# Hybrid attention and retention block on 8 cores: an eleventh weight buffer, row tiles taken whole, low parts of rows shared out anew

## The chip, the cores and the metric

The kernel runs on the 8 cores of one Trainium2 chip. Each core computes one chunk of 64 of the 512 frames, with all the weights; the cores exchange nothing. The metric is the device time of the slowest core in microseconds (us). Engines are named as in the profile: PE is TensorE, DVE is VectorE, ACT is ScalarE, POOL is GpSimd and SP is SyncE, whose queue issues all DMA transfers.

## The reference

```python
def reference(x, meta_tokens, norm_mix_pre, w_in, attn_sinks, w_out, norm_mix_post,
              norm_ffn_pre, w_up, w_down, norm_ffn_post):
    h = jnp.concatenate([pad, meta, x], axis=1)          # 48 pad, 16 meta, 512 frames, 1024 wide
    a = _rmsnorm(h, norm_mix_pre[layer])
    proj = a @ w_in[layer]
    q_a, k_a, v_a, q_r, k_r, v_r, g_r, gate_a, gate_r = jnp.split(proj, SPLIT_OFFSETS, axis=-1)
    o_a = _window_attention_with_sinks(q_a, k_a, v_a, attn_sinks[layer])
    o_r = _retention(q_r, k_r, v_r, g_r)
    mixed = jax.nn.sigmoid(gate_a) * o_a + jax.nn.sigmoid(gate_r) * o_r
    h = h + _rmsnorm(mixed @ w_out[layer], norm_mix_post[layer])
    f = _rmsnorm(h, norm_ffn_pre[layer])
    f = jnp.square(jax.nn.relu(f @ w_up[layer])) @ w_down[layer]
    h = h + _rmsnorm(f, norm_ffn_post[layer])
    return h[:, CHUNK:]
```

All in float32. Attention looks at a window of two chunks and the meta tokens; retention looks at all frames before, with rotated queries and keys and a decay per head.

## The kernel before

Each core loads the rows that it needs as four tiles of 128 rows x 1024 (`rows`): its own chunk with the one before it, and 384 older rows. All weights, 66 slots of 128 x 2048 float32 (1.049 MB), stream through SBUF once, in the order of a table `STEPS`; a slot holds two steps. The steps are the four key heads of retention (`K`, two steps each), its queries (`qr`), the keys and values of attention (`kv`), its queries (`qa`), the gates (`g`, `ga`, `gr`), the values of retention (`v`), the output projection (`wo`), the way up (`up`) and down (`dn`) of the MLP.

**Buffers.** A ring of `RAW` places (10) holds the slots; extra places join the ring when memory comes free: one of `raw_hi` when the last key head is done, two of `raw_krot` when the retention scores are, five of `raw_late` when the mixer's output is turned. SP issues the loads in order. Each waits until the last tenant of its place is used up (`step_done`), and what stands behind it in the queue waits too.

**Two parts of a number.** For the keys (and `kv`) each operand is split into a rounded high part and a low part, the rest. ACT makes the high part (`w_hi`, `xw_hi`), DVE the low part (`w_lo`, `xw_lo`), in place of the raw weights, and PE runs three products for each: high with high, high with low, low with high. In the retention stage the rows are split likewise (`r_hi` by ACT, `rows_low` by DVE and POOL).

**The start.** PE turns the row tiles (eight blocks of 128 x 128 each, `turn_rows`), DVE weighs them with the norm's weights (`weigh`) into `krot`, ACT rounds them (`xw_hi_part`), DVE takes the low parts (`xw_lo_part`). Weighing and rounding go by halves of a tile. PE turns tiles 0 and 1, runs the first sixteen key products of the first half of the keys (`key_product`, in two pieces), then turns tiles 2 and 3 and runs the others (`first_keys`).

**The middle.** Behind the last key head DVE rotates it (`k_products`), adds the mask to the attention scores (`softmax_mask`, line 719), takes the maximum and the bias of the exponential (lines 725 and 728), packs a low part (line 746), takes the low parts of row tiles 2 and 3 (line 742) and weighs the retention scores with the decay (`weaken`, line 752). PE waits with the turning of these scores (line 975) for all four pieces of `weaken`. POOL ends the rotation (lines 405 and 407), clears two buffers (432, 434) and takes the low parts of row tiles 0 and 1 (line 418). The products of the state (`ret_rows`, from line 986) need all low parts.

Of the kernel before, what the change touches and what calls it, by code (L numbers as in the profile page):

```python
# [33 lines left out]
RAW = 10  # L34
# [52 lines left out]
WARM_START, WARM_MIX, WARM_SUM, WARM_RESIDUAL = 0, 0, 0, 0  # L87
# [3 lines left out]
def hybrid_block(nc, small, w_first, x_rows, meta_rows, post_in, weights, cos_sin_in, decay_in, mask_in, out):  # L91
    ctx = ExitStack()
    with ctx:
# [19 lines left out]
        warm = keep("warm", [P, P])  # L113
# [35 lines left out]
        q_nat = m_buf("q_nat", [P, COLS])  # L149
        kv_nat = m_buf("kv_nat", [P, COLS])  # L150
# [47 lines left out]
        th_a = l_buf("th_a", [P, COLS])  # L198
# [10 lines left out]
        small_landed, turned, first_hi = sem("small_landed"), sem("turned"), sem("first_hi")  # L209
# [125 lines left out]
        def _(sp):  # L335
# [41 lines left out]
        def _(pool):  # L377
# [6 lines left out]
            def own_columns():  # L384

                pool.wait_ge(xw_ready, 2)
                nc.gpsimd.tensor_copy(xo[:], xw32(0)[:, :, OWN]).then_inc(xo_ready, 1)
# [47 lines left out]
            rows_lo(0)  # L435
            rows_lo(1)
# [11 lines left out]
        def _(act):  # L448
# [21 lines left out]
            def xw_hi_part(i, a):  # L470
                f = slice(4 * a, 4 * a + 4)
                act.wait_ge(xw_ready, 2 * i + a + 1)
                nc.scalar.activation(xw_hi[:, f, ctx_cols(i)], xw32(i)[:, f, :], ACT.Copy).then_inc(xw_hi_ready, 1)

            def first_weights(a):
                act.wait_ge(*arrival(0))
                c = slice(512 * a, 512 * a + 512)
                nc.scalar.activation(hi_of(0)[:, c], raw_of(0)[:, c], ACT.Copy).then_inc(hi_ready if a else first_hi, 1)  # L478
# [138 lines left out]
            xw_hi_part(0, 0)  # L617
            xw_hi_part(0, 1)
            xw_hi_part(1, 0)
            first_weights(0)  # L620
            xw_hi_part(1, 1)
            first_weights(1)
            done[0] = 1
            split_until(2)
            for i in range(2, 4):
                for a in range(2):
                    xw_hi_part(i, a)
# [33 lines left out]
        def _(dve):  # L661
# [9 lines left out]
            def weigh(i, a):  # L671
                f = slice(4 * a, 4 * a + 4)
                dve.wait_ge(turned, 2 * i + a + 1)
# [160 lines left out]
            for i in range(2):  # L834
                for a in range(2):
                    weigh(i, a)
# [6 lines left out]
            for a in range(2):  # L843
                weigh(2, a)
# [532 lines left out]
```

## Time and profile before

| what | value |
|---|---|
| time of three runs | 240.24, 241.94 and 245.57 us, median 241.94 |
| time of the profiled execution | 240.07 us |
| its span on the slowest core (core 2) | 238.5 us (the cores: 234.9 to 238.5) |
| PE, DVE, ACT, POOL busy on core 2 | 214.1, 71.5, 57.1, 31.6 us |
| moved by DMA | 73.19 MB, on average 307 GB/s over the span |

A span runs from the first to the last instruction of a core; the time is that of the whole execution. PE is busy 90% of the span and the DMA queue has packets under way for 90.8% of it, so neither share alone tells what bounds the kernel; the stages have to be looked at one by one.

### The profile page before, as it was taken

To read this page: it belongs to the slowest core of one execution; us is meant where nothing else is said; L and a number is where in the kernel's file an instruction comes from. 1 tells how busy PE (TensorE), PEld (TensorE's weight loads), DVE (VectorE), ACT (ScalarE), POOL (GpSimd) and SP (SyncE) were. 2 spreads that over 40 slices of the span, in tenths; PEclk is the share of its full clock that TensorE was granted. 3 is DMA by queue.
4 is the path that set the end of the run, shared out by engine and by line. 5 is a ranking of instruction groups with operands and counts; after the bars stand their busy time and mean duration, and the time that the engine had idled before them with its cause. 6 is when DMAs were issued, how large, how long until landed. Compare 5 with 4: busy or idle time off the path is not lost.

```text
span 238.5 us, 3864 instructions; the slowest of 8 cores (234.9 to 238.5 us)
## 1 busy us (share of the span) xinstructions
PE 214.1 (90%) x1482; PEld 139.9 (59%) x1482; DVE 71.5 (30%) x115; ACT 57.1 (24%) x114; POOL 31.6 (13%) x45
## 2 busy tenths in 40 slices
PE   5779999999999999979999999999999999666481
PEld 1579959689753795434878775643333366444350
DVE  0379090444580204696002023133221130000003
ACT  2544153021348315464003221111111010000001
POOL 1100063143143102910000000000000000000000
PEclk9999999999999999997999999999999999999999
DMA  5999999999999981999999799999999999999941
GB/s 107 305 319 331 349 338 349 316 336 349 339 320 261 299 323 38 306 305 341 339 346 392 258 304 320 313 345 338 356 341 338 350 338 337 346 356 330 376 174 44
DMA packets 11142, 73.19 MB, mean 307 GB/s; under 512 B 1250, under 2 KB 1762, under 8 KB 2804
## 3 DMA queue, kind: packets, MB, share of 16 engines
q1 hardware_dynamic: 11124, 72.94, 90.8%
q8 instruction: 12, 0.20, 0.3%
q14 instruction: 6, 0.05, 0.1%
HBM read 72.68 MB, written 0.26 MB: 306 GB/s over the span
## 4 chain that ended last, share of the span: by engine, by line
PE 60%; DMA 16%; SPq 14%; DVE 5%; ACT 2%; issue 2%; POOLq 0%; DVEq 0%; ACTq 0%
PE ps L1069 21%; DMA raw_late<-in_weights 13%; SPq L345 13%; PE ps L1173 12%; PE ps L1192 7%; PE ps L1162 3%; DMA rows<-in_x_rows 3%; PE ps L1076 2%; PE ps L986 2%; PE ps L987 2%; PE ps L988 2%; ACT prob L525 1%; PE ps L1153 1%; PE ps L1156 1%; PE ps L920 1%
## 5 line engine op out<-in xcount | busy, mean ns | idle before, releaser
L1173 PE MATMUL ps<-raw,xo 128*64 128x512 f32 x128 | 30.8, 613 | 0.0
L668 DVE TENSOR_TENSOR w_lo<-raw,w_hi 128x1024 fp32r<-128x1024 f32 x12 | 17.3, 1452 | 13.4 <-ACT w_hi L457 13.4
L1192 PE MATMUL ps<-raw,ut 128*64 128x256 f32 x144 | 16.8, 382 | 4.3 <-DMA raw<-in_weights 4.3
L1069 PE MATMUL ps<-xw_hi,w_hi 128*128 128x264 f32 x128 | 19.2, 307 | 1.5 <-ACT w_hi L478 1.5
L1069 PEld LDWEIGHTS ps<-xw_hi,w_hi 128*128 128x128 f32 x128 | 17.7, 205 | 4.3 <-issue 4.3
L1173 PEld LDWEIGHTS ps<-raw,xo 128*64 128x64 f32 x128 | 8.4, 140 | 14.5 <-issue 13.5
L1069 PE MATMUL ps<-xw_lo,w_hi 128*128 128x264 f32 x128 | 16.9, 284 | 0.0
L1069 PE MATMUL ps<-xw_hi,w_lo 128*128 128x264 f32 x128 | 16.8, 283 | 0.0
L1192 PEld LDWEIGHTS ps<-raw,ut 128*64 128x64 f32 x144 | 10.7, 137 | 10.3 <-issue 6.7
L457 ACT ACTIVATE w_hi<-raw 128x1024 fp32r<-128x1024 f32 x11 | 11.5, 1057 | 20.6 <-PE ps L1069 16.2
L1069 PEld LDWEIGHTS ps<-xw_lo,w_hi 128*128 128x128 f32 x128 | 16.0, 188 | 0.0
L1069 PEld LDWEIGHTS ps<-xw_hi,w_lo 128*128 128x128 f32 x128 | 16.0, 188 | 0.0
L1192 PE MATMUL ps<-raw_late,ut 128*64 128x256 f32 x80 | 9.7, 384 | 5.1 <-DMA raw_late<-in_weights 5.1
L444 POOL TENSOR_TENSOR stat<-stat,neg_half 128x1 f32<-128x1 f32 x3 | 1.6, 540 | 90.2 <-DVE stat L804 90.2
L1173 PE MATMUL ps<-raw,fx 128*64 128x512 f32 x56 | 13.4, 599 | 0.0
L705 DVE TENSOR_TENSOR krot<-ps,cos_sin 128x528 f32<-128x528 f32 x8 | 5.6, 701 | 24.3 <-PE ps L1069 24.3
L405 POOL TENSOR_TENSOR krot<-krot,k_part 128x528 f32<-128x528 f32 x4 | 5.3, 1322 | 47.9 <-DVE k_part L707 47.9
L897 DVE TENSOR_TENSOR y<-ps,post 128x256 f32<-128x256 f32 x1 | 0.4, 425 | 36.5 <-ACT u_nat L593 36.5
L1192 PEld LDWEIGHTS ps<-raw_late,ut 128*64 128x64 f32 x80 | 6.3, 136 | 8.5 <-issue 7.2
L593 ACT ACTIVATE u_nat<-ps 128x256 f32<-128x256 f32 x2 | 0.8, 384 | 40.3 <-PE ps L1192 40.3
L986 PE MATMUL ps<-p_hi,r_hi 128*128 128x256 f32 x32 | 9.4, 293 | 0.0
L987 PE MATMUL ps<-p_lo,r_hi 128*128 128x256 f32 x32 | 9.1, 283 | 0.0
(193 smaller groups left out, 305.1 us busy)
## 6 DMA issues: line engine op xcount, KB each, us to landing
raw<-in_weights SPq DMA_DIRECT2D x47, 1024.0 KB, 16.3
raw_late<-in_weights SPq DMA_DIRECT2D x10, 1024.0 KB, 26.9
raw_krot<-in_weights SPq DMA_DIRECT2D x5, 1024.0 KB, 17.6
raw_hi<-in_weights SPq DMA_DIRECT2D x3, 1024.0 KB, 10.4
rows<-in_x_rows SPq DMA_DIRECT2D x4, 512.0 KB, 8.4
raw<-in_w_first SPq DMA_DIRECT2D x2, 512.0 KB, 9.1
cos_sin<-in_cos_sin SPq DMA_DIRECT2D x1, 528.0 KB, 12.3
decay<-in_decay SPq DMA_DIRECT2D x1, 528.0 KB, 29.9
```

The source lines that it names most:

```text
L345: sp.dma_start(raw_slot(slot).rearrange("p a c -> p (a c)"), weights[slot]).then_inc(raw_landed[SLOT_PLACE[slot]], 16)
L405: nc.gpsimd.tensor_tensor(krot[:, 2 * hd, :], krot[:, 2 * hd, :], k_part[:, 0], ALU.subtract)
L457: nc.scalar.activation(hi_of(s), raw_of(s), ACT.Copy).then_inc(hi_ready, 1)
L668: nc.vector.tensor_tensor(lo_of(s), raw_of(s), f32(hi_of(s)), ALU.subtract).then_inc(lo_ready, 1)
L705: nc.vector.tensor_tensor(krot[:, 2 * hd + e].rearrange("p (a c) -> p a c", a=2), key_ps[0], cos_sin[:, e].rearrange("p (a c) -> p a c", a ...
L986: mm(pa_ps(f), r_hi[:, t, x], p_hi[:, t, :], start=t == 0 and f % 2 == 0, stop=False, skip_group_check=True)
L987: mm(pa_ps(f), r_hi[:, t, x], p_lo[:, t, :], start=False, stop=False, skip_group_check=True)
L988: last = mm(pa_ps(f), rows_low[:, t, x], p_hi[:, t, :], start=False, stop=False, skip_group_check=True)
L1069: last = mm(key_ps[part][:, n, :], wk[:, k * P:(k + 1) * P], x[:, k, n * HALF:(n + 1) * HALF], start=n_pass == 0 and k == 0, stop=n_pass = ...
L1162: last = mm(dst, pa[:, part, 2 * s_half + u, :], w[:, s_half * COLS + u * 256:s_half * COLS + u * 256 + 256], start=part == 0 and u == 0, ...
L1173: last = mm(bank(g)[half * Q:half * Q + Q], x[:, part, :], w[:, half * COLS:(half + 1) * COLS], start=s == FIRST[g], stop=s == LAST[g])
L1192: last = mm(dst[half * Q:half * Q + Q], x[:, part, :], w[:, at:at + 2 * P], start=s == FIRST[kind, idx], stop=s == LAST[kind, idx])
```

## The change

Five things are changed. The ring has eleven places; every slot at which an extra place joins moves by one, since it is counted from `RAW`, and the wait for a tenant is for one slot earlier. The memory for it is found by writing `th_a` into `q_nat` and by a smaller `warm`. At the start the third row tile is loaded ahead of the second half of the first weights; PE turns three tiles ahead of the first key product, and weighing and rounding take whole tiles. DVE takes the low parts of rows 0 and 1, directly behind the last rotation, and POOL those of rows 2 and 3, in its old place. Some waits and an empty warming loop go.

```diff
-RAW = 10
+RAW = 11
...
-        warm = keep("warm", [P, P])
+        warm = keep("warm", [P, 4])
...
+        th_a = q_nat
...
-        th_a = l_buf("th_a", [P, COLS])
...
             sp.dma_start(raw[:, 0, 0, :], w_first[0]).then_inc(first_landed, 16)
+            load_rows(2)
             sp.dma_start(raw[:, 0, 1, :], w_first[1]).then_inc(raw_landed[0], 16)
-            load_rows(2)
             load_rows(3)
...
-            rows_lo(0)
-            rows_lo(1)
+            rows_lo(2)
+            rows_lo(3)
...
+            def xw_hi_part(i):
+                act.wait_ge(xw_ready, i + 1)
+                nc.scalar.activation(xw_hi[:, :, ctx_cols(i)], xw32(i), ACT.Copy).then_inc(xw_hi_ready, 1)
...
+            xw_hi_part(0)
+            split_until(1)
+            xw_hi_part(1)
             split_until(2)
+            xw_hi_part(2)
+            xw_hi_part(3)
...
+            def weigh(i):
+                dve.wait_ge(turned, i + 1)
+                nc.vector.tensor_tensor(xw32(i), turned_ps(i), cols[:, 0, :].unsqueeze(2).to_broadcast([P, KT, P]), ALU.mult).then_inc(xw_ready, 1)
...
+            weigh(0)
+            weigh(1)
             xw_lo_part(0)
...
             xw_lo_part(1)
+            weigh(2)
             split_until(1)
+            weigh(3)
             split_until(2)
...
-                ("K", 3, 1): [lambda: k_products(3)],
-                ("g", 0, 4): [rows_pack_lo, lambda: rows_lo(2), lambda: rows_lo(3)],
+                ("K", 3, 1): [lambda: k_products(3), lambda: rows_lo(0), lambda: rows_lo(1)], ("g", 0, 4): [rows_pack_lo],
...
-                for i in range(2):
+                for i in range(3):
                     turn_rows(i)
```

On SP the transfers at the head of the queue stand so, first before and then after the change; `rows` are row tiles, `raw` weights.

```order
L348 DMA rows<-in_x_rows 128x1024 x2
L354 DMA raw<-in_w_first 128x1024
L355 DMA raw<-in_w_first 128x1024
L348 DMA rows<-in_x_rows 128x1024 x2
L358 DMA cos_sin<-in_cos_sin 128x1056
L345 DMA raw<-in_weights 128x2048 x3
L361 DMA m_in<-in_meta_rows 16x1024
L345 DMA raw<-in_weights 128x2048 x6
L366 DMA decay<-in_decay 128x1056
```

```order
L347 DMA rows<-in_x_rows 128x1024 x2
L353 DMA raw<-in_w_first 128x1024
L347 DMA rows<-in_x_rows 128x1024
L355 DMA raw<-in_w_first 128x1024
L347 DMA rows<-in_x_rows 128x1024
L357 DMA cos_sin<-in_cos_sin 128x1056
L344 DMA raw<-in_weights 128x2048 x3
L360 DMA m_in<-in_meta_rows 16x1024
L344 DMA raw<-in_weights 128x2048 x7
L365 DMA decay<-in_decay 128x1056
```

The third row tile has moved ahead of the second half of the first weights, and ten slots instead of nine follow the first without a wait.

On PE the program begins so, before and after; products on `first,rows` turn row tiles, those on `xw_hi,w_hi` are the first key products.

```order
L1084 MATMUL ps<-post_src 128x512 x2
L1076 MATMUL ps<-first,rows 128x128 x16
L1069 MATMUL ps<-xw_hi,w_hi 128x264 x16
L1076 MATMUL ps<-first,rows 128x128 x16
L1069 MATMUL ps<-xw_lo,w_hi 128x264 x16
L1069 MATMUL ps<-xw_hi,w_lo 128x264 x16
```

```order
L1066 MATMUL ps<-post_src 128x512 x2
L1059 MATMUL ps<-first,rows 128x128 x24
L1052 MATMUL ps<-xw_hi,w_hi 128x264 x16
L1059 MATMUL ps<-first,rows 128x128 x8
L1052 MATMUL ps<-xw_lo,w_hi 128x264 x16
L1052 MATMUL ps<-xw_hi,w_lo 128x264 x16
```

Eight of the turns have moved from behind the first sixteen key products to ahead of them.

On DVE, between the last key rotation (`krot`, `k_part`) and the weakened scores (`p_sb`), before and after:

```order
L707 TENSOR_TENSOR k_part<-ps,cos_sin 128x528
L716 TENSOR_SCALAR sink<-late_in 128x8
L719 TENSOR_TENSOR prob<-ps,late_in 128x288 x4
L725 TENSOR_REDUCE soft<-prob 128x8
L728 SCALAR_TENSOR_TENSOR soft<-soft,sink 128x8
L731 TENSOR_TENSOR soft<-late_in,soft 128x8
L746 TENSOR_TENSOR r_pack<-m_in,r_pack 16x1024
L742 TENSOR_TENSOR rows_low<-rows,r_hi 128x1024 x2
L752 TENSOR_TENSOR p_sb<-ps,decay 128x264 x4
```

```order
L694 TENSOR_TENSOR k_part<-ps,cos_sin 128x528
L729 TENSOR_TENSOR rows_low<-rows,r_hi 128x1024 x2
L703 TENSOR_SCALAR sink<-late_in 128x8
L706 TENSOR_TENSOR prob<-ps,late_in 128x288 x4
L712 TENSOR_REDUCE soft<-prob 128x8
L715 SCALAR_TENSOR_TENSOR soft<-soft,sink 128x8
L718 TENSOR_TENSOR soft<-late_in,soft 128x8
L733 TENSOR_TENSOR r_pack<-m_in,r_pack 16x1024
L739 TENSOR_TENSOR p_sb<-ps,decay 128x264 x4
```

The two low parts of rows have moved from just ahead of the weakening to just ahead of the mask.

## Rows read from the trace of the kernel before

**Rows 1.** The page, slices of 1/40 of the span: bytes moved, core 2.

```profile
GB/s 107 305 319 331 349 338 349 316 336 349 339 320 261 299 323 38 306 305 341 339 346 392 258 304 320 313 345 338 356 341 338 350 338 337 346 356 330 376 174 44
```

**Rows 2.** Windows, core 2, then core 4: busy by engine, granted clock, DMA share, GB/s.

```profile
core 2: us, PE busy (x) PEld busy (x) DVE busy (x) ACT busy (x) POOL busy (x), PEclk, DMA share, GB/s
86.00:96.00 10.00, 10.00 (x79) 7.34 (x81) 2.81 (x5) 4.36 (x5) 2.15 (x2) 1.00 0.39 156
96.00:130.00 34.00, 31.57 (x226) 20.34 (x216) 14.24 (x25) 10.59 (x31) 6.24 (x5) 0.95 1.00 334
130.00:142.00 12.00, 12.00 (x152) 9.09 (x154) 2.24 (x5) 3.06 (x7) 0.00 (x0) 1.00 0.88 300
142.00:228.00 86.00, 76.24 (x514) 37.99 (x510) 13.40 (x32) 6.87 (x19) 2.03 (x4) 1.00 0.99 342
...
96.00:130.00 34.00, 31.47 (x222) 20.83 (x220) 15.13 (x27) 10.71 (x31) 5.40 (x4) 1.00 1.00 329
130.00:142.00 12.00, 12.00 (x153) 8.55 (x151) 2.19 (x5) 2.76 (x6) 0.94 (x2) 1.00 0.95 332
142.00:228.00 86.00, 73.79 (x495) 37.16 (x491) 12.57 (x30) 6.57 (x17) 1.08 (x2) 1.00 0.98 339
```

**Rows 3.** Waits of the DMA queue (SP), core 2: total, times, longest us.

```profile
SPq L338 <- PE ps L1069: 42.2, 4, 11.9
```

**Rows 4.** The chain that ended last, core 2: start us, us, what.

```profile
198.96 31.92 DMA raw_late<-in_weights
```

**Rows 5.** The cores: span and mean granted clock.

```profile
core 4: 238.2 us, clock 0.988
```

**Rows 6.** Timeline of VectorE, core 2, 94 to 108 us: start, us, what [idle before].

```profile
94.24 0.69 DVE L707 TENSOR_TENSOR k_part<-ps,cos_sin 128x528 f32<-128x528 f32 x1
...
97.01 1.55 DVE L719 TENSOR_TENSOR prob<-ps,late_in 128x288 f32<-128x288 f32 x4 [1.81 <-PE ps L953]
...
100.19 2.07 DVE L728 SCALAR_TENSOR_TENSOR soft<-soft,sink 128x8 f32<-128x8 f32 x1 [0.18 <-DVE soft L725]
...
102.57 1.22 DVE L746 TENSOR_TENSOR r_pack<-m_in,r_pack 16x1024 fp32r<-16x1024 f32 x1
103.81 2.36 DVE L742 TENSOR_TENSOR rows_low<-rows,r_hi 128x1024 fp32r<-128x1024 f32 x2
106.09 1.44 DVE L752 TENSOR_TENSOR p_sb<-ps,decay 128x264 f32<-128x264 f32 x4
```

**Rows 7.** Timeline of TensorE at the turned scores: core 2, then core 4.

```profile
107.79 2.16 PE L975 MATMUL ps<-first,p_sb 128*128 128x128 f32 x10 [2.06 <-DVE p_sb L752]
...
107.04 1.28 PE L975 MATMUL ps<-first,p_sb 128*128 128x128 f32 x10 [2.15 <-DVE p_sb L752]
```

**Rows 8.** Window of core 2, columns as in rows 2.

```profile
107.00:110.00 3.00, 2.21 (x12) 1.74 (x14) 2.79 (x9) 1.66 (x4) 0.00 (x0) 0.67 0.99 320
```

**Rows 9.** Timeline, core 2, 31 to 36 us: GpSimd, then VectorE.

```profile
32.81 2.31 POOL L407 TENSOR_TENSOR krot<-krot,k_part 128x528 f32<-128x528 f32 x1
...
32.54 3.65 DVE L668 TENSOR_TENSOR w_lo<-raw,w_hi 128x1024 fp32r<-128x1024 f32 x2
```

**Rows 10.** Timeline of GpSimd, core 2, 92 to 108 us.

```profile
95.13 1.32 POOL L407 TENSOR_TENSOR krot<-krot,k_part 128x528 f32<-128x528 f32 x1
96.38 0.96 POOL L432 MEMSET r_pack<- 80x1024 f32 x1
...
97.54 4.71 POOL L418 TENSOR_TENSOR rows_low<-rows,r_hi 128x1024 fp32r<-128x1024 f32 x2
```

**Rows 11.** The page, DMA issues: KB each, median us from issue to landing.

```profile
raw<-in_w_first SPq DMA_DIRECT2D x2, 512.0 KB, 9.1
```

**Rows 12.** Timeline of VectorE and ScalarE, core 2, at the start.

```profile
9.23 0.69 DVE L674 TENSOR_TENSOR krot<-ps,first 128x512 f32<-128x512 f32 x1 [4.57 <-PE ps L1076]
...
13.81 1.04 ACT L457 ACTIVATE w_hi<-raw 128x1024 fp32r<-128x1024 f32 x1
```

**Rows 13.** Timeline of TensorE, core 2, at the start.

```profile
8.03 3.65 PE L1076 MATMUL ps<-first,rows 128*128 128x128 f32 x16 [1.37 <-DMA rows<-in_x_rows]
13.16 3.94 PE L1069 MATMUL ps<-xw_hi,w_hi 128*128 128x264 f32 x16 [1.48 <-ACT w_hi L478]
...
19.73 2.21 PE L1069 MATMUL ps<-xw_lo,w_hi 128*128 128x264 f32 x16
```

More of the change, by code:

```diff
@@ L384, in own_columns @@
             def own_columns():
-                pool.wait_ge(xw_ready, 2)
+                pool.wait_ge(xw_ready, 1)
                 nc.gpsimd.tensor_copy(xo[:], xw32(0)[:, :, OWN]).then_inc(xo_ready, 1)
@@ L841, in _ @@
             xw_lo_part(1)
+            weigh(2)
             split_until(1)
-            for a in range(2):
-                weigh(2, a)
+            weigh(3)
             split_until(2)
-            for a in range(2):
-                weigh(3, a)
             for i in range(2, 4):
@@ L1065, in wait_bank, with key_product @@
                     pe.wait_ge(relu_ready, 3)
-            def key_product(part, n, n_pass, wk, x, ks=range(KT)):
-                for k in ks:
+            def key_product(part, n, n_pass, wk, x):
+                for k in range(KT):
                     last = mm(key_ps[part][:, n, :], wk[:, k * P:(k + 1) * P], x[:, k, n * HALF:(n + 1) * HALF],
@@ L1076, in turn_rows @@
                     last = nc.tensor.transpose(turned_ps(i)[:, f, :], rows[:, i, f * P:(f + 1) * P], ident)
-                    if f % 4 == 3:
-                        last.then_inc(turned, 1)
+                last.then_inc(turned, 1)
             def first_keys():
@@ L1086, in first_keys @@
                 pe.wait_ge(small_landed, 16)
-                for i in range(2):
+                for i in range(3):
                     turn_rows(i)
                 for n in range(2):
+                    pe.wait_ge(xw_hi_ready, 2 * n + 2)
                     if n == 0:
                         pe.wait_ge(xm_hi_ready, 1)
-                        pe.wait_ge(xw_hi_ready, 3)
-                        pe.wait_ge(first_hi, 1)
-                        pe.wait_ge(xw_ready, 4)
-                        key_product(0, 0, 0, hi_of(0), xw_hi, range(0, 4))
-                        pe.wait_ge(xw_hi_ready, 4)
-                        pe.wait_ge(hi_ready, 1)
-                        key_product(0, 0, 0, hi_of(0), xw_hi, range(4, KT))
-                    else:
-                        pe.wait_ge(xw_hi_ready, 8)
-                        key_product(0, 1, 0, hi_of(0), xw_hi)
-                    pe.wait_ge(hi_ready, 2)
-                    key_product(1, n, 0, hi_of(1), xw_hi)
+                        pe.wait_ge(xw_ready, 2)
+                    for part in range(2):
+                        pe.wait_ge(hi_ready, part + 1)
+                        key_product(part, n, 0, hi_of(part), xw_hi)
                     if n == 0:
-                        turn_rows(2)
                         pe.wait_ge(post_ready, 1)
@@ L1117, in first_keys @@
                             last.then_inc(step_done, 1)
-            def keep_warm(count):
-                for _ in range(count):
-                    mm(ps[:, 2, 0:P], warm[:], warm[:], start=True, stop=True)
             def step_products(s, step):
```

31 lines of the change are left out of this document (2 added, 29 removed).

## The prediction

> **What bounds the kernel now.** I read the page's slices first, then each core's clock, then a table of windows, then the chain and the waits of the DMA queue, and last the two short stretches that the change touches.
>
> The page's transfer row [rows 1] stands near 340 GB/s almost everywhere, with one hole in the sixteenth slice (38 GB/s, 89 to 95 us) and a dip in the 23rd (258 GB/s, 131 to 137 us). The windows say it in numbers [rows 2]: on core 2 transfers run at 334 and 342 GB/s from 96 to 130 and from 142 to 228 us, but at 156 GB/s from 86 to 96 us (the DMA engines are busy 0.39 of it) and at 300 from 130 to 142 us. The hole is made by buffers: SP's longest waits are for the key products, 42.2 us in four waits [rows 3]. A load may go out only when the last tenant of its place is used up, and two key steps (12 us of products) free no more than one place. The chain then shows who ends the kernel [rows 4]: the last load is issued at 198.96 us and lands 31.92 us later, at 230.88 us. After it come two steps of products and the last norm, 7.6 us to the end of the span. So up to about 165 us TensorE sets the pace and, through the places it frees, the transfers; from about 198 us the transfers alone do. What ends the kernel is the date at which the queue last ran dry plus the bytes still to come at about 340 GB/s. I forecast each term by what it does to that sum. Two kinds of core matter: core 2 (the slowest, 238.5 us) and core 4 (238.2 us [rows 5]), which after the hole runs at 329, 332 and 339 GB/s, that is, without the second dip [rows 2].
>
> **Part 1, the eleventh buffer.** One weight load is 128 x 2048 x 4 B, 1.049 MB. With one place more, each load that waits for a tenant waits for the tenant one slot earlier; while the queue idles in the key stage one more load has already gone, and when the key step ends the queue restarts at the same date with 1.049 MB less ahead of it. From there to the end it is full. At 342 GB/s that is 3.07 us on core 2, at 339 GB/s 3.09 us on core 4 [rows 2]. The hole is large enough: 0.61 of 10 us is idle, 6.1 us, and the extra load fills 3.1 of them. Bounds: 0 if the rate after the hole falls by as much as is gained (96 to 130 us runs at 334, not 342), 3.2 us at core 4's 329 GB/s. The extra places of the later stages (the low-part buffer, the rotated keys, the five late ones) also move by one slot; the loads from 152 us on are issued far ahead and hide that. The loads of the decay table and the mask are queued behind one more weight load; both are read tens of us later, so this costs nothing. I take -3.1 us.
>
> **Part 2, the low parts of rows.** Now VectorE rounds off rows 2 and 3 just before it weakens the scores: the two take 2.36 us from 103.81, the weakening runs 106.09 to 107.53 [rows 6], and TensorE, with nothing else to do, waits 2.06 us for it and turns the scores from 107.79 (core 2) or from 107.04 after 2.15 us (core 4) [rows 7]. After the change VectorE does rows 0 and 1 right after the last key rotation, at 94.9, and GpSimd does rows 2 and 3.
>
> What this costs: the stretch at 32 us shows the same meeting. VectorE's two subtractions of 128x1024 take 3.65 us there instead of the 2.36 of [rows 6], and GpSimd's second rotation takes 2.31 us [rows 9] where the same instruction takes 1.32 at 95.13 [rows 10]: they take turns. So I expect 94.9 + 3.65 = 98.5 for VectorE, and GpSimd one us late: its rotation ends at 97.45, its memsets at 98.6, its two low parts (4.71 us) at 103.3. The mask addition moves from 97.01 to 98.65 and ends at 100.2. TensorE wants the scores' banks at 100.29, so this is just hidden. The small operation of the maximum took 2.07 us from 100.19 to 102.26, just until GpSimd's low parts ended at 102.25 [rows 6, 10]; I expect it to end one us later, at 103.3. Behind it: the packed low part (1.2 us) to 104.8, the weakening to 106.2 instead of 107.5. TensorE's turns start at about 106.5, 1.3 us earlier. ScalarE's exponentials are one us late in turn, so the low part of the scores is ready at about 110.6; on core 4's times the state products start 1.1 us earlier. On core 2 the turns and the four steps behind the wait took longer (2.16 us against 1.28), with a granted clock of 0.67 in 107 to 110 us [rows 8], between the levels of 1.2 and 2.4 GHz; without a long idle ahead I expect 1.6 us of that back too.
>
> What it is worth: only what the dip at 130 to 142 us holds, since transfers are saturated before and after. Core 2 moved (342 - 300) x 12 us = 0.50 MB less than it could, 1.5 us. Core 4 moved (339 - 332) x 12 = 0.08 MB less, 0.25 us [rows 2]. I take -1.5 us on core 2 and -0.25 us on core 4. The bounds are 0 and 2.7 us.
>
> The Trainium skill, page "SBUF — State Buffer", section "SBUF: two separate sides", says that VectorE with two SBUF inputs and GpSimd lock one port pair for a whole instruction, but only against a GpSimd operation that reads SBUF. A memset reads none, so by that rule the two memsets run beside VectorE's second low part; by the rule that everything takes turns they would end 1.0 us later, and that is the second rival.
>
> **Part 3, row tiles whole, three ahead.** Thirty-two turns and 112 products stay. The third tile is now loaded third: issued at about 3.3 us, and with the 9.1 us of that place in the queue [rows 11] it lands at about 12.8, the second half of the first weights at 14.1. TensorE turns it at 12.9 to 14.6. Scaling: a whole tile takes about 1.25 us on VectorE (two pieces of 0.69) and 1.04 on ScalarE [rows 12]. Tile 0 is turned at 10.0, weighed at 11.35, rounded at 12.5; weights 0 at 13.5; tile 1 (turned 11.7, weighed 13.05) at 14.6; weights 1 at 15.65. The first product starts at 14.7 instead of 13.16, sixteen at the pace of 3.94 us end near 18.2, and eight turns instead of sixteen end near 19.7. Now the same point is 19.73 [rows 13]. The later start and the shorter turns cancel. VectorE's first low weights end at 18.8 and the second at 22.1, both before TensorE asks (21.7 and 22.7); with an earlier start there the second would be late by some 0.3 us. I take 0. The bounds come from the pace: sixteen such products take 3.94 us here and 2.21 us a little later [rows 13], a core may gain or lose 1.7 us by where its clock rises. The rest (the borrowed q_nat, the small warm tile, no wait for it) has other work over it.
>
> **The sum.** Core 4: 238.2 - 3.1 - 0.25 = 234.85. Core 2: 238.5 - 3.1 - 1.5 = 233.9. The slowest is core 4, 234.9. The profiled execution took 240.07 us, 1.57 beyond its span: 236.5, a change of -3.5 us, 1.5%. That execution lies 1.87 us below the median shown, 241.94, and near the fastest of the three (240.24). I place a new set's middle a little above the sum: 237.2 us.
>
> **Rivals.** (A) Bandwidth takes it back: eight cores restart at once, and the rate after the hole stays at 334, even 329 GB/s to the end. Core 4 has 43 loads from the hole, 45.1 MB; at 331 instead of 339 that is 3.2 us more, which eats the 3.1: 240. For it: the lower rate from 96 to 130 us. Against it: 339 to 342 from 142 to 228 us with all cores loading. (B) The memsets take their turn too, or the small sink operation behind the low parts meets GpSimd's first low part (2.35 us): the mask comes at 101.2 to 102.6, TensorE loses 1 to 2.3 us at the retention scores, and nothing of part 2 is left: -3.1 + 0 to 1.2, about 238.3. (C) The cores that set the end profit fully: the dip gone everywhere and an earlier start, -1.5 to -2.7 and -1 more: 234.8. (D) Slower than before: TensorE has 1.2 us more idle time between its turns and the first product, and stays at the pace of 3.94 us for sixteen through all 112 products of the first key head. Each group of sixteen at that pace costs 1.7 us more than now [rows 13]; against the 3.5 us of the sum the break-even is two such groups, and all five that come after 19.73 give 8.6 us, 245.2 us. For it: the idle before the first product; against it: from 14.7 on TensorE never rests, as it does now from 13.16, and core 2 has its faster pace at 19.73.
>
> The Trainium skill, page "TensorE: Matmul & The Clock Gate", section "What's actually happening", has the clock halved by idleness and restored by steady work; by that rule (D) does not last, since the products are steady work, and one or two groups cost 1.7 to 3.4 us.
>
> That the buffer does nothing because loads never wait is excluded by the 42.2 us of [rows 3].
>
> **How the numbers follow.** Forecast 0.52 (235.5 to 238.7), A 0.15 (239 to 240.8), B 0.12 (238 to 239.5), C 0.15 (234 to 235.5), D 0.06 (above 241). About 2% is what a measurement of this kernel tells from no change. The line of -2% is 237.1 from 241.94, nearer 236.3 from the faster runs: C and about four tenths of the forecast lie below it, 0.38; D gives 0.05 beyond +2%; the rest is 0.57. The range 234.3 to 240.8 holds all but the ends.
>
> **What would show it.** The hole's busy share near 0.7 instead of 0.39; the dip on core 2 filled; the last landing 3 us or more earlier; TensorE's wait ahead of the turned scores under 1 us; GpSimd's second rotation of the last head at 2.3 us; the first low-part products near 19.7. It is wrong if the rate after 96 us drops, or if the cores' first steps spread far more than now.

## The result and the profile after

| set | kernel before, us | changed kernel, us | ratio |
|---|---|---|---|
| first | median 241.34 (240.24 to 245.57, 4 runs) | median 251.14 (250.06 to 255.09, 4 runs) | 1.0422 [1.0314, 1.0529] |
| second, another chip | median 243.68 (242.50 to 245.63, 23 runs) | median 244.98 (242.31 to 246.70, 12 runs) | 1.0039 [1.0008, 1.0071] |
| third, a third chip | median 248.04 (246.84 to 249.10, 11 runs) | median 249.11 (246.84 to 254.59, 8 runs) | 1.0043, of the medians |

The first set says 4% slower, where 237.2 us had been forecast; the two later ones say that nothing measurable is left of the gain. Now and then the cores of one die, or of both, run at a lower granted clock, whatever the kernel, and the execution takes some per cent longer; ratios leave such executions out where they can be told apart, and in the third set, where all have it, the medians are compared. In the first set every run of the changed kernel had two or more cores at a mean granted clock of 0.88. Of the kernel before the cores are on record for the profiled run alone, which had none, and its times end at 245.57 us. So the effect of the change itself can't be read from the times of that set, only from the cores without the lower clock.

The cores of the changed kernel's profiled execution (250.53 us; span and mean granted clock):

```profile
core 0: 241.0 us, clock 0.979
...
core 4: 238.4 us, clock 0.979
core 5: 236.6 us, clock 0.984
...
core 7: 249.0 us, clock 0.879
```

Cores 2, 3, 6 and 7 stand at 0.88 and take 247 to 249 us. Cores 0, 1, 4 and 5 stand at 0.98 to 0.99 and take 236.6 to 241.0; the same cores of the kernel before took 238.0, 234.9, 238.2 and 235.6. A window of core 7 shows what the four have in common:

```profile
115.00:245.00 130.00, 128.70 (x822) 70.32 (x818) 17.33 (x40) 12.56 (x32) 2.02 (x4) 0.81 0.85 289
```

For 130 us the granted clock is 0.81, between its two levels of 1.2 and 2.4 GHz, while TensorE is busy 128.70 of 130.00 us. Transfers have slack there. From 115 to 160 us they run at 264 GB/s, where core 7 of the kernel before, its clock at 1.00, had 341 (changed kernel, then kernel before):

```profile
115.00:160.00 45.00, 44.72 (x347) 31.15 (x345) 6.32 (x16) 6.69 (x16) 0.94 (x2) 0.81 0.77 264
115.00:160.00 45.00, 44.49 (x390) 30.10 (x389) 8.59 (x23) 8.79 (x24) 1.48 (x3) 1.00 0.99 341
```

And the chain of core 7 has no weight load near its end, but 224 products in one piece, so on such a core TensorE's pace sets the end, not the last landing:

```profile
213.75 29.59 PE ps L1161 x224
```

What follows is read on core 4, whose span is 238.4 us in place of 238.2 [rows 5].

**Transfers.** Windows of core 4, columns as in rows 2:

```profile
core 4: us, PE busy (x) PEld busy (x) DVE busy (x) ACT busy (x) POOL busy (x), PEclk, DMA share, GB/s
86.00:96.00 10.00, 10.00 (x92) 7.04 (x92) 4.70 (x6) 3.90 (x4) 3.23 (x2) 1.00 0.62 213
96.00:130.00 34.00, 29.63 (x181) 18.44 (x178) 15.71 (x23) 9.12 (x27) 6.11 (x5) 0.90 0.98 319
130.00:142.00 12.00, 11.62 (x142) 9.18 (x142) 1.66 (x4) 3.49 (x6) 0.00 (x0) 1.00 0.72 246
142.00:228.00 86.00, 77.97 (x546) 39.81 (x542) 14.76 (x33) 7.40 (x21) 2.02 (x4) 1.00 1.00 337
102.00:109.00 7.00, 5.26 (x24) 3.24 (x26) 5.36 (x11) 3.51 (x18) 0.10 (x1) 0.51 1.00 322
```

And the two windows of the kernel before that rows 2 don't have, core 4:

```profile
86.00:96.00 10.00, 10.00 (x94) 7.14 (x93) 2.82 (x5) 4.08 (x5) 2.98 (x3) 1.00 0.44 158
102.00:109.00 7.00, 4.85 (x34) 2.39 (x32) 6.76 (x14) 4.94 (x22) 0.00 (x0) 1.00 0.97 310
```

The eleventh buffer does its work in the hole: 213 GB/s in place of 158. But the second dip, which core 4 hardly had (332 GB/s [rows 2]), is now deep: 246 GB/s from 130 to 142 us. The last load is issued at 198.68 us and takes 31.94:

```profile
198.68 31.94 DMA raw_late<-in_weights
```

It lands at 230.62 us, where before it landed at 230.48. What the buffer won in the hole was given back from 96 to 142 us, most of it in the dip. The last row of the changed kernel's windows tells where to look: 102 to 109 us has a granted clock of 0.51, near the lower level of 1.2 GHz, where the kernel before had 1.00.

**The middle.** Timeline of VectorE on core 4: start, us, what [idle before]:

```profile
93.77 3.66 DVE L729 TENSOR_TENSOR rows_low<-rows,r_hi 128x1024 fp32r<-128x1024 f32 x2
97.35 4.79 DVE L703 TENSOR_SCALAR sink<-late_in 128x8 f32<-128x8 f32 x1
102.05 1.54 DVE L706 TENSOR_TENSOR prob<-ps,late_in 128x288 f32<-128x288 f32 x4
...
105.23 0.17 DVE L715 SCALAR_TENSOR_TENSOR soft<-soft,sink 128x8 f32<-128x8 f32 x1 [0.18 <-DVE soft L712]
```

GpSimd on the same core:

```profile
94.05 2.29 POOL L406 TENSOR_TENSOR krot<-krot,k_part 128x528 f32<-128x528 f32 x1
96.29 0.94 POOL L431 MEMSET r_pack<- 80x1024 f32 x1
97.18 0.30 POOL L433 MEMSET p_pack<- 80x256 f32 x1
97.45 4.66 POOL L417 TENSOR_TENSOR rows_low<-rows,r_hi 128x1024 fp32r<-128x1024 f32 x2
```

TensorE on the same core, and under it two rows of the kernel before:

```profile
95.71 3.65 PE L1142 MATMUL ps<-raw,xo 128*64 128x512 f32 x16
103.73 6.34 PE L949 MATMUL ps<-krot,qrot 128*64 128x264 f32 x32 [4.37 <-DVE prob L706]
...
111.72 1.31 PE L958 MATMUL ps<-first,p_sb 128*128 128x128 f32 x10
...
115.69 0.38 PE L969 MATMUL ps<-p_hi,r_hi 128*128 128x256 f32 x1
```

```profile
99.45 3.73 PE L966 MATMUL ps<-krot,qrot 128*64 128x264 f32 x32
...
110.98 0.39 PE L986 MATMUL ps<-p_hi,r_hi 128*128 128x256 f32 x1
```

VectorE's two low parts take 3.66 us and GpSimd's second rotation 2.29, as forecast. GpSimd's two memsets run beside VectorE's second low part in 0.94 and 0.30 us, no longer than in the kernel before (0.95 and 0.31). Then comes the sink operation, line 703: 128x8 numbers, 4.79 us. Its row starts at 97.35 us, 0.10 us ahead of GpSimd's low parts, and ends when these end, at 102.1. (Rows of one engine overlap a little: VectorE's second low part ends at 97.43.) Everything of VectorE stands behind it: the mask addition starts at 102.05 (on this core at 96.17 before; 98.65 was forecast on the times of core 2), and TensorE waits 4.37 us for it ("<-DVE prob L706"). After the wait the retention scores take 6.34 us instead of 3.73, at the lower clock of the 102 to 109 us window. The operation of the maximum (line 715) now takes 0.17 us and the wait for the turned scores is gone, as the part meant, but the state products start at 115.69 us in place of 110.98, 4.7 us late. The sum fits: 4.37 + (6.34 - 3.73) - 2.15 (the old wait [rows 7]) is 4.8, less the 0.25 us by which this core was early. The other cores agree: on all eight the sink operation takes 4.78 or 4.79 us, TensorE waits 4.36 or 4.37 us, and the 32 products take 5.10 to 6.67 us, where all eight of the kernel before took 3.73.

The kernel before had the same meeting in small. On its core 4 the operation, then ahead of the mask with nothing of VectorE's low parts before it, took 0.35 us instead of the 0.16 that it takes with GpSimd held back (below), and ended when GpSimd's first rotation did (94.34 us):

```profile
94.02 0.35 DVE L716 TENSOR_SCALAR sink<-late_in 128x8 f32<-128x8 f32 x1
```

```profile
93.02 1.32 POOL L405 TENSOR_TENSOR krot<-krot,k_part 128x528 f32<-128x528 f32 x1 [14.70 <-DVE k_part L707]
```

**The start.** TensorE on core 4, from the third tile on:

```profile
12.82 1.94 PE L1059 MATMUL ps<-first,rows 128*128 128x128 f32 x8 [1.73 <-DMA rows<-in_x_rows]
14.41 3.26 PE L1052 MATMUL ps<-xw_hi,w_hi 128*128 128x264 f32 x16
17.51 1.03 PE L1059 MATMUL ps<-first,rows 128*128 128x128 f32 x8
18.30 2.20 PE L1052 MATMUL ps<-xw_lo,w_hi 128*128 128x264 f32 x16
```

The third tile is turned from 12.82 us, the first product starts at 14.41, sixteen take 3.26 us, and the low-part products start at 18.30; on this core they did at 18.90 before. On core 2 they start at 17.29, before at 19.73.

### The profile page after: what moved, and what is told of

The parts are those of the page before. It is cut to its first block, busy times and chain, and to the rows that moved or that the text cites. A ratio compares the mean times of both kernels' runs of the same rounds, so it can differ in the third digit from the quotient of the medians.

```text
span 249.0 us, 3843 instructions; the slowest of 8 cores (236.6 to 249.0 us)
## 1 busy us (share of the span) xinstructions
PE 232.9 (94%) x1482; PEld 146.2 (59%) x1482; DVE 75.1 (30%) x111; ACT 56.0 (22%) x109; POOL 32.6 (13%) x45
## 4 chain that ended last, share of the span: by engine, by line
PE 85%; DVE 6%; DMA 4%; issue 2%; ACT 1%; SPq 1%; POOLq 0%; DVEq 0%; ACTq 0%
PE ps L1142 22%; PE ps L1161 21%; PE ps L1052 19%; DMA rows<-in_x_rows 4%; PE ps L1131 4%; PE ps L949 2%; PE ps L969 2%; DVE sink L703 2%; PE ps L970 2%; PE ps L971 2%; PE ps L898 1%; PE ps L1059 1%; DVE krot L692 1%; PE ps L903 1%; PE ps L1211 1%
## 5 line engine op out<-in xcount | busy, mean ns | idle before, releaser
L1161 PE MATMUL ps<-raw,ut 128*64 128x256 f32 x176 | 23.7, 437 | 0.0
L1161 PEld LDWEIGHTS ps<-raw,ut 128*64 128x64 f32 x176 | 14.3, 157 | 8.7 <-issue 0.2
L1052 PEld LDWEIGHTS ps<-xw_hi,w_hi 128*128 128x128 f32 x128 | 16.7, 195 | 3.1 <-issue 3.1
L1052 PE MATMUL ps<-xw_hi,w_hi 128*128 128x264 f32 x128 | 18.1, 295 | 0.3 <-issue 0.3
L1142 PE MATMUL ps<-raw,fx 128*64 128x512 f32 x64 | 18.1, 705 | 0.0
L456 ACT ACTIVATE w_hi<-raw 128x1024 fp32r<-128x1024 f32 x12 | 12.6, 1056 | 22.2 <-PE ps L1052 10.2
L1142 PE MATMUL ps<-raw_late,fx 128*64 128x512 f32 x40 | 10.9, 701 | 0.0
L1142 PEld LDWEIGHTS ps<-raw,fx 128*64 128x64 f32 x64 | 4.8, 155 | 9.2 <-issue 9.1
L949 PE MATMUL ps<-krot,qrot 128*64 128x264 f32 x32 | 6.1, 558 | 4.4 <-DVE prob L706 4.4
L971 PE MATMUL ps<-p_hi,rows_low 128*128 128x256 f32 x32 | 9.8, 305 | 0.0
```

Source lines behind the costliest of these rows:

```text
L456: nc.scalar.activation(hi_of(s), raw_of(s), ACT.Copy).then_inc(hi_ready, 1)
L949: last = mm(ps[u * Q:u * Q + Q, 4 + n, 0:HALF], qrot[:, f, :], krot[:, f, c * HALF:(c + 1) * HALF], start=e == 0, stop=e == 1)
L971: last = mm(pa_ps(f), rows_low[:, t, x], p_hi[:, t, :], start=False, stop=False, skip_group_check=True)
L1052: last = mm(key_ps[part][:, n, :], wk[:, k * P:(k + 1) * P], x[:, k, n * HALF:(n + 1) * HALF], start=n_pass == 0 and k == 0, stop=n_pass = ...
L1142: last = mm(bank(g)[half * Q:half * Q + Q], x[:, part, :], w[:, half * COLS:(half + 1) * COLS], start=s == FIRST[g], stop=s == LAST[g])
L1161: last = mm(dst[half * Q:half * Q + Q], x[:, part, :], w[:, at:at + 2 * P], start=s == FIRST[kind, idx], stop=s == LAST[kind, idx])
```

## The experiments

The spans and rows of an experiment are of one profiled execution, the ratios are to the kernel before on the same chip, which is not always the chip of the profiles that it is laid beside.

**The sink operation first.** The changed kernel with this one operation moved ahead of VectorE's two low parts.

```diff
-                ("K", 3, 1): [lambda: k_products(3), lambda: rows_lo(0), lambda: rows_lo(1)],
+                ("K", 3, 1): [lambda: k_products(3), sink_sign, lambda: rows_lo(0), lambda: rows_lo(1)],
...
-            def softmax_mask():
+            def sink_sign():
                 dve.wait_ge(late_landed, 16 * 2)
                 nc.vector.tensor_scalar(sink[:], sink_in, -1.0, None, ALU.mult).then_inc(nsink_ready, 1)
+
+            def softmax_mask():
```

> The changed kernel with one operation moved: the negation of the sinks (128x8) goes ahead of the two low parts of rows on VectorE instead of behind them. Theory 1 (the loss comes from that small operation, which waits 4.79 us behind GpSimd's two low parts and holds up the mask and TensorE): VectorE reaches the mask near 98.7 us, TensorE's 4.4 us wait ahead of the retention scores goes, the turned scores start about 5 us earlier than in the changed kernel, and the time falls to 235 to 238 us. If the granted clock of 0.81 on half of the cores is set off by the long idle of TensorE there, it goes too; if it comes from something else in the change (the fuller transfers, the start), it stays and the time is still near 247 to 250. Theory 2 (the start or the buffer costs the time): still above 245 us.

Measured: 237.15, 238.47 and 239.58 us, ratio 0.9885 [0.9827, 0.9943]; a fourth run, 250.08 us, had cores 0 and 1 at 0.87 to 0.88. The middle of the three lies 0.5 us above the range expected. VectorE and then TensorE on core 0:

```profile
94.16 0.34 DVE L703 TENSOR_SCALAR sink<-late_in 128x8 f32<-128x8 f32 x1
94.42 3.46 DVE L731 TENSOR_TENSOR rows_low<-rows,r_hi 128x1024 fp32r<-128x1024 f32 x2
97.81 1.54 DVE L708 TENSOR_TENSOR prob<-ps,late_in 128x288 f32<-128x288 f32 x4
```

```profile
99.59 3.73 PE L951 MATMUL ps<-krot,qrot 128*64 128x264 f32 x32
...
105.89 1.28 PE L960 MATMUL ps<-first,p_sb 128*128 128x128 f32 x10 [0.85 <-DVE p_sb L741]
```

The operation takes 0.34 us there, the mask addition starts at 97.81, and TensorE asks for the banks at 99.59 without a wait at full pace (3.73 us). The wait at the turned scores is 0.85 us where it was 2.06 (core 0 before). The place of one instruction of eight columns is the whole difference between this kernel and the changed one. What the forecast wanted of the transfers is seen too: on core 4 the dip is gone (335 GB/s from 130 to 142 us), and the last load lands at 226.24 us, 4.2 earlier than before:

```profile
193.32 32.92 DMA raw_late<-in_weights
```

**The old low parts.** The changed kernel with part 2 taken back, so the buffer and the start.

```diff
-            rows_lo(2)
-            rows_lo(3)
+            rows_lo(0)
+            rows_lo(1)
...
-                ("K", 3, 1): [lambda: k_products(3), lambda: rows_lo(0), lambda: rows_lo(1)], ("g", 0, 4): [rows_pack_lo],
+                ("K", 3, 1): [lambda: k_products(3)], ("g", 0, 4): [rows_pack_lo, lambda: rows_lo(2), lambda: rows_lo(3)],
```

> The changed kernel with the low parts of rows where they were before (VectorE rows 2 and 3 just ahead of the weakening, GpSimd rows 0 and 1): the buffer and the start alone. Theory 1: the 4.79 us wait of the sinks' operation and the clock of 0.81 are gone, the 2.06 us wait of TensorE for the weakened scores is back; 3.1 us from the buffer remain: 236 to 238.5 us. Theory 2 (start or buffer): above 245 us, with cores at 0.81.

Measured: 239.56 and 238.73 us, ratio 0.989 [0.9845, 0.9935]; three more, 249.72 to 255.88 us, had cores 0 and 1 at 0.83 to 0.88. The two lie up to 1.1 us above the range expected. Without part 2 the change is faster, so part 2 is what ate it.

**The low parts alone.** The kernel before with only the low parts moved.

```diff
-            rows_lo(0)
-            rows_lo(1)
+            rows_lo(2)
+            rows_lo(3)
...
-                ("K", 3, 1): [lambda: k_products(3)],
-                ("g", 0, 4): [rows_pack_lo, lambda: rows_lo(2), lambda: rows_lo(3)],
+                ("K", 3, 1): [lambda: k_products(3), lambda: rows_lo(0), lambda: rows_lo(1)],
+                ("g", 0, 4): [rows_pack_lo],
```

> The kernel before with the low parts moved as in the change, ten buffers and the old start. Theory 1: the sinks' operation waits 4.8 us, TensorE is 4 to 7 us later behind the retention scores, half of the cores or more at 0.81 from about 115 us on; 250 to 254 us, as slow as the changed kernel or slower, since the buffer's 3 us are missing. Theory 2: within 2% of the kernel before.

Measured: 244.78, 246.1 and 245.0 us, ratio 1.0144 [1.0095, 1.0194]; a fourth run, 260.02 us, had cores 4 and 5 at 0.83. The same row as in the changed kernel, here on core 5:

```profile
98.13 4.77 DVE L716 TENSOR_SCALAR sink<-late_in 128x8 f32<-128x8 f32 x1
```

Part 2 costs 1.4% by itself, with ten buffers and the old start. Theory 1 is right on the wait and wrong on the rest. 250 to 254 us were expected, with half of the cores at 0.81, and three runs of four have no core below 0.97. So the wait in the middle doesn't always bring that clock about. The dip is there on all eight cores (218 to 256 GB/s from 130 to 142 us), without the eleventh buffer.

**The buffer alone.**

```diff
-RAW = 10
+RAW = 11
...
+        th_a = q_nat
...
```

> The kernel before with the eleventh buffer alone (with the memory for it: the borrowed q_nat and the small warm tile). By the prediction's first term it is 3.1 us faster than before: 237 to 238.5 us, with the DMA share in the hole of the key stage near 0.7 instead of 0.39. If fuller transfers lower TensorE's clock, cores at 0.81 show here. If bandwidth takes the gain back, no change.

Measured: 238.67, 237.22 and 238.29 us, ratio 0.9845 [0.9794, 0.9897], 3.7 us of 241.7; a fourth run, 250.65 us, had cores 0 and 1 at 0.87 to 0.88. Windows of core 4, columns as in rows 2, and the last load of its chain:

```profile
86.00:96.00 10.00, 10.00 (x87) 7.33 (x90) 2.82 (x5) 4.44 (x5) 2.58 (x3) 1.00 0.73 238
96.00:130.00 34.00, 31.53 (x230) 20.77 (x224) 15.16 (x27) 10.69 (x31) 5.83 (x5) 1.00 1.00 323
130.00:142.00 12.00, 12.00 (x152) 8.56 (x149) 1.84 (x4) 2.76 (x6) 0.94 (x2) 1.00 0.99 309
142.00:228.00 86.00, 75.20 (x510) 38.28 (x508) 12.92 (x31) 6.56 (x17) 1.08 (x2) 1.00 0.98 333
```

```profile
195.77 33.21 DMA raw_late<-in_weights
```

The hole is 0.73 busy (0.44 before). The last load is issued at 195.77 us (197.30 before) and takes as long as before, 33.2 us, so it lands 1.5 us earlier, at 228.98. The other half of the 3.1 us went into the rate, 333 GB/s from 142 to 228 us instead of 339 [rows 2]: 86 us x 6 GB/s is 0.5 MB, 1.5 us. That is rival A in small. Over all eight cores the latest landing is at 229.45 us, before at 230.88. The time of the slowest core nevertheless gains 3.7 us over the set; profiles of two executions on different chips show where, not how much.

**The start alone.** The changed kernel with ten buffers and the old low parts (the edit of that experiment).

```diff
-RAW = 11
+RAW = 10
...
```

> The kernel before with the new start alone (tiles whole, three turned ahead, third tile loaded earlier), ten buffers, low parts as before. The prediction's third term: no change, within 0.5 us (241 to 242.5). Buffer and start together came out 0.8 us above the buffer alone, so if the start costs something it is some 0.5 to 1 us.

Measured: median 244.25 us (243.19 to 245.70) against 243.68, ratio 1.0022 [0.9985, 1.0059]: nothing. The product of the three parts alone is 1.0022 x 0.9845 x 1.0144 = 1.0009, and the changed kernel measured 1.0039 beside it; the parts add up, within their intervals.

**Buffer, low parts and the sink operation first, with the old start.** The edits of the buffer alone, of the low parts alone and of the sink operation first, together, on the kernel before.

> The kernel before with the eleventh buffer and the low parts moved with the sinks' operation ahead of them, and the old start. If the new start costs 0 to 0.8 us, this is the fastest: 237 to 238.3 us; if the start is neutral, it equals the first experiment (238.4).

Measured: median 240.65 us (239.75 to 242.07), ratio 0.9847 [0.9803, 0.9891]. It is no better than the buffer alone (0.9845, on another chip). So moving the low parts, even without their cost, brings nothing that these runs can tell from zero. Each ratio is known to 0.4 or 0.5%, about 1 us, so a gain at the low end of the term, -0.25 to -1.5 us, would not be seen.

**One low part on GpSimd behind the memsets.** The changed kernel, the third low part back on VectorE late.

```diff
-            rows_lo(2)
             rows_lo(3)
...
-                ("K", 3, 1): [lambda: k_products(3), lambda: rows_lo(0), lambda: rows_lo(1)], ("g", 0, 4): [rows_pack_lo],
+                ("K", 3, 1): [lambda: k_products(3), lambda: rows_lo(0), lambda: rows_lo(1)], ("g", 0, 4): [rows_pack_lo, lambda: rows_lo(2)],
```

> The changed kernel with one low part of rows on GpSimd behind the memsets instead of two; the third (rows 2) goes to VectorE just ahead of the weakening. Theory 1 (the sinks' operation waits until GpSimd's unbroken row of operations ends): it takes 2.4 us instead of 4.79, TensorE waits about 2 us instead of 4.4 ahead of the retention scores, and the time lies some 2 to 3 us under the changed kernel's, 239.5 to 241.5 us. If it waited for something else (the loads of the mask, the scores), it stays near 4.8 us.

Measured: median 240.34 us (240.11 to 240.72), ratio 0.9858 [0.9814, 0.9902]. VectorE and GpSimd on core 6:

```profile
101.35 2.48 DVE L702 TENSOR_SCALAR sink<-late_in 128x8 f32<-128x8 f32 x1
```

```profile
101.45 2.35 POOL L417 TENSOR_TENSOR rows_low<-rows,r_hi 128x1024 fp32r<-128x1024 f32 x1
```

The sink operation waits for as long as GpSimd works, one low part now: 2.48 us. TensorE's wait ahead of the retention scores is 1.19 us, and they take 3.94; on the other cores the wait is 1.30 to 2.08 us and the scores take 3.78 to 5.43. The time is that of the buffer alone.

**GpSimd held back.** The changed kernel; GpSimd starts its low parts when the sink operation has ended.

```diff
+            pool.wait_ge(nsink_ready, 1)
             rows_lo(2)
             rows_lo(3)
```

> The changed kernel, but GpSimd starts its two low parts only when VectorE's small sink operation has ended. Nothing else moves. Theory (the sink operation loses its place in SBUF to GpSimd's two low parts, and holds the whole of VectorE): it ends right behind the memset that runs beside it, at about 98.0 us, its wait falls from 4.8 to under 1 us, the mask addition starts near 98.0 instead of 102, TensorE's wait of 4.4 us at the retention scores goes, and the ratio to the kernel before is 0.985 to 0.992, as with the sink operation ahead of the low parts (0.989). Rival (two subtractions of VectorE at that place are what costs, by whatever they delay): the ratio stays at 1.004. Rival 2 (it is the memset that makes the sink operation slow): the sink operation still takes over 1 us.

Measured: median 244.6 us (243.51 to 246.62, 6 runs) against 248.04 (11 runs), 0.986. On that chip all executions of all kernels had cores 4 to 7 at a lower granted clock (0.86 to 0.94), the kernel before too, so the medians are set against each other. VectorE and GpSimd on core 1:

```profile
97.81 0.16 DVE L704 TENSOR_SCALAR sink<-late_in 128x8 f32<-128x8 f32 x1
97.88 1.54 DVE L707 TENSOR_TENSOR prob<-ps,late_in 128x288 f32<-128x288 f32 x4
```

```profile
97.64 0.30 POOL L433 MEMSET p_pack<- 80x256 f32 x1
98.18 4.70 POOL L417 TENSOR_TENSOR rows_low<-rows,r_hi 128x1024 fp32r<-128x1024 f32 x2 [0.24 <-DVE sink L704]
```

Here nothing moved but one semaphore, and the order of issue is the same. The operation takes 0.16 us, and TensorE no longer waits for the mask on any core. So it isn't the memset that costs microseconds, and the two subtractions do no harm where they are: what costs 4.6 us is that GpSimd's subtractions start 0.1 us behind the operation. Whether a memset delays it at all can't be read here: the one beside it ends at 97.94 us, 0.06 behind VectorE's low parts (97.88).

**Memsets last.** The changed kernel with GpSimd's memsets behind its low parts, so that its first one is already waiting beside VectorE's second.

```diff
-            nc.gpsimd.memset(f32(r_pack[:]), 0.0).then_inc(packs_clear, 1)
             pool.wait_ge(krot_ready, RH)
-            nc.gpsimd.memset(f32(p_pack[:]), 0.0).then_inc(packs_clear, 1)
             rows_lo(2)
             rows_lo(3)
+            nc.gpsimd.memset(f32(r_pack[:]), 0.0).then_inc(packs_clear, 1)
+            nc.gpsimd.memset(f32(p_pack[:]), 0.0).then_inc(packs_clear, 1)
```

> The changed kernel, but GpSimd clears its two small buffers behind its two low parts instead of ahead of them, so that its first low part starts beside VectorE's low parts and is under way when the sink operation is issued. Theory (VectorE's small operation waits as long as GpSimd has a next subtraction ready): both engines' subtractions alternate until about 98.5 us, then the sink operation waits through the rest of GpSimd's two, until about 101.5 to 102.5; PE waits 3 to 4.5 us at the retention scores, ratio 1.00 to 1.01. Rival (it gets in at the next boundary between two instructions of GpSimd, and missed it only because a memset stood ahead): it waits under 2.5 us, the mask addition starts before 100.5, ratio 0.985 to 0.995. ScalarE rounds the packed rows later in both, after the memsets, near 103 us; that may add up to 1 us.

Measured: median 247.11 us (245.76 to 247.78, 9 runs) against 248.04, 0.996. VectorE, then GpSimd with its two low parts apart (duration ns min/median/max, first and last start), then TensorE, all on core 1:

```profile
97.95 2.33 DVE L703 TENSOR_SCALAR sink<-late_in 128x8 f32<-128x8 f32 x1
100.19 1.54 DVE L706 TENSOR_TENSOR prob<-ps,late_in 128x288 f32<-128x288 f32 x4
```

```profile
L417 POOL TENSOR_TENSOR rows_low<-rows,r_hi x2: 2352/2724/3097, 97.2 to 100.2; 128x1024 fp32r<-128x1024 f32 x2
```

```profile
101.87 5.88 PE L949 MATMUL ps<-krot,qrot 128*64 128x264 f32 x32 [1.70 <-DVE prob L706]
```

The theory as I had put it fails, and the rival stands: the operation is issued at 97.95, GpSimd's second low part only starts at 100.2, and the operation ends at 100.28. It went in at the boundary between the two, after 2.33 us. TensorE waits 1.70 us. The ratio lies between the two cases, as it should, and just outside the rival's 0.985 to 0.995.

**The changed kernel again, twice.** No edit. The first:

> The changed kernel once more, unaltered, beside the experiments. Theory 1a (the granted clock of 0.81 that half of its cores showed comes and goes on its own and has nothing to do with the change): executions without it take 242 to 244 us, since the kernel with the low parts moved alone took 245.3 and the buffer alone gives about 3 us. Theory 1b (the change sets it off): at least one core pair near 0.88 in nearly every execution, 250 us.

The second:

> The changed kernel once more, unaltered. Theory (its own effect is nil, and the 4.2% of the first comparison was a granted clock of 0.81 on four cores for some 130 us): undisturbed executions give 1.000 to 1.007. Rival (the later start of TensorE or its wait of 4.4 us brings that clock about): on this chip too most executions have four or more cores at a mean granted clock of 0.88 and take 248 to 256 us, while those of the kernel before do not.

Measured: 1.0039 [1.0008, 1.0071] in 12 runs, and 1.0043 of the medians in 8 (there cores 4 to 7 have the lower clock in both kernels; one execution at 254.59 us had cores 0 to 3 at 0.88 too). The first set's 4.2% didn't come back in either. The first of the two lies a little above the 242 to 244 us expected (median 244.98).

## Why the prediction was wrong

Two things stand between the forecast and the first set's 251.14 us. Part 2 cost time instead of giving some. With it the change comes out at 1.004 instead of some 0.98 to 0.985, about 5 us (the 1.004 is of the second set). The other 3.8%, about 9 us, goes with the clock of 0.81, for which the sum has no term, and whose cause stays open (below).

**The bound** was read rightly for a core at full clock: the last load's landing sets the end, and it moves with the date at which the queue last ran dry. It was the hole at 86 to 96 us; when TensorE fell behind by 4.7 us in the middle, it became the dip at 130 to 142 us, and the 3 us were lost by the very rule that the prediction set up.

**Part 1, -3.1 us: right** within what the runs can tell. By itself it measured 3.7 us (2.5 to 5.0 by the interval). On core 4 of the profiled execution about half of it is lost again to a rate of 333 instead of 339 GB/s, which the term left out.

**Part 2, -0.25 to -1.5 us: this is the step that failed**, in its clause "the mask addition moves from 97.01 to 98.65 and ends at 100.2 ... so this is just hidden". It costed the subtractions (3.65, measured 3.66) and GpSimd's delay (one us, measured 0.97 in the rotation), and left 0.15 us for the sink operation behind them (98.5 to 98.65). It took 4.79 us. TensorE then lost 4.37 us waiting and 2.6 us at the lower clock, and only 2.15 of it came back at the turned scores. Alone the part measured +1.4% (3.5 us of 242), where a gain was forecast. Rival B had the mechanism, but its price came from one low part of GpSimd (2.35 us), where the operation waited through two, and it put the damage at 0 to 1.2 us, without the slower scores behind the wait. Its own dates were not followed through either: a mask that starts at 101.2 to 102.6 and takes 1.55 us holds TensorE, which wants the banks at 100.29, for 2.5 to 3.9 us, not 1 to 2.3. A step with 0.1 us in hand should have had the loss of its cover priced.

The Trainium skill, page "SBUF — State Buffer", section "SBUF: two separate sides", has VectorE (in a mode that uses both of its port pairs, or with two SBUF inputs) and GpSimd share one port pair (a read and a write port of SBUF), and gives it to whichever "starts first", for the whole instruction. The sink operation has one input; no row says in which mode it ran, only that it waited as that rule has it. The traces agree that it is an instruction at a time: 2.33 us behind one low part in the experiment with the memsets last. They agree too that a memset is left alone by an operation with two inputs: the two took 0.94 and 0.30 us beside VectorE's second low part. Of the forecast's two rules for them, the one by which they run beside it came out. Which side started first in the changed kernel can't be settled. The operation's row starts 0.10 us ahead of GpSimd's, but only 0.02 us lie between the end of VectorE's low parts (97.43) and the start of GpSimd's (97.45). What the rule doesn't explain is the second boundary: with one instruction's wait the operation would have ended at 99.8 us; it ended at 102.1.

**Part 3, 0: right**, 1.0022 [0.9985, 1.0059]. The third tile's turn at 12.82 us was forecast for 12.9, the first product at 14.41 for 14.7, and the low-part products at 18.30 for 19.7. The forecast was made on core 2's times, so it is 1.4 us on paper, and 0.6 against the same core before (18.90); it still gained nothing at the end. Rival D didn't happen: the first sixteen products ran at 3.26 us and the next at 2.20.

**Rival A** is seen in small in the buffer's run; **C** stood at 234.8 us, 0.970 of 241.94; the best kernels reached 0.9845.

**What stays open.** The first set's 4.2% goes with the lowered clock, in the profiled execution 0.81 on four cores for 130 us. Executions like it are not the changed kernel's alone: on the chip of the first experiments three of seven executions of the kernel before took 253.14 to 254.14 us, with cores 0 and 1 at 0.87 to 0.88, and three of five with the old low parts and one of four each with the buffer alone, the sink operation first and the low parts alone went alike. But in the first set it was four of four, against none of four as far as the times of the kernel before tell, and in the last set one of eight against none of eleven. Whether the wait in the middle makes it likelier is not settled: 0 of 12 in the second set, and three runs of four with the low parts alone, say that it does not force it.

Open too is why the operation waits for two instructions in the one case and for one in the other. What differs in the rows is when it comes. In the kernel before, with the sink operation first, and with the memsets last, it comes while an instruction of GpSimd is under way, and goes in at that instruction's end, ahead of the next (94.37, 94.50 and 100.28 us). In the changed kernel it comes 0.1 us ahead of the first of two, and waits for both. No run separates that from other differences.

The fastest kernels here are the buffer alone (0.9845) and the buffer with the low parts and the sink operation first (0.9847); both beat the kernel before and the changed one. Against the other variants that keep the buffer and free the sink operation (0.986 to 0.989) the intervals overlap.

## What to carry to other kernels

Work moved onto another engine's idle time is priced with all instructions that stand behind it in that queue, the tiny ones first: where VectorE and GpSimd work on SBUF at once, place small operations that others wait for ahead of the crossing, or hold the other engine back by a semaphore (the two made this kernel 1.2 and 1.4% faster than before, where it was 0.4% slower). And when a step is called "just hidden", ask at once what its miss costs: here the wait, then the slower clock after it, then the buffers freed late, which took back what an unrelated part had won.

## What the runs showed of the hardware

- A one-input operation of VectorE on 128x8 numbers took 0.16 us with GpSimd held back, 0.34 and 0.35 us where GpSimd's rotation ended 0.3 us behind its start, 2.33 and 2.48 us behind one subtraction of GpSimd (128x1024), and 4.77 to 4.79 us behind two in a row.
- GpSimd's memsets of 80x1024 and 80x256 numbers took 0.94 and 0.30 us beside a subtraction of VectorE, where its rotation took 2.29 us instead of 1.32.
- After a wait of TensorE of 4.37 us the granted clock of core 4 was 0.51 from 102 to 109 us. On eight cores 32 products took 5.10 to 6.67 us behind that wait in place of 3.73. With waits of 1.19 to 2.08 us, on another chip, they took 3.78 to 5.43.
- The granted clock stood at 0.81, between its two levels of 1.2 and 2.4 GHz, for 130 us on four cores while TensorE was busy 97 to 99% of that time; these cores' spans were 247 to 249 us beside 237 to 241.
